# An encoder block on eight cores: half of the FF1 product behind the mixing half, by seven quarter products

**Profile.** The page is one execution under the profiler, slowest core; times in us unless marked ns, Lnnn a source line. Parts: engine busy times, 40 slices in busy tenths (PEclk is TensorE's granted clock), DMA queues, the critical chain, the costliest instruction groups (busy, mean ns, idle before and its releaser), DMA issues.

```text
span 2601.9 us, 49262 instructions; the slowest of 8 cores (2577.3 to 2601.9 us)
## 1 busy us (share of the span) xinstructions
PE 2460.0 (95%) x15276; PEld 1209.8 (46%) x15276; DVE 1676.6 (64%) x2871; ACT 1135.6 (44%) x2051; POOL 826.5 (32%) x971
## 2 busy tenths in 40 slices
PE   3566999999999999999999999989999999999998
PEld 2333455555555555555554554433444444444443
DVE  3554676777777777767677666345666666666666
ACT  3553565665666566666656565555010010010110
POOL 1221122222222222222212222243455555555554
PEclk7878999999999999999999999999999999999999
DMA  9573444444544455454554553587444444444452
GB/s 270 153 155 104 110 130 123 132 126 122 133 126 127 118 137 124 116 138 111 138 128 115 128 133 107 158 209 238 165 176 152 190 178 161 179 180 172 167 189 103
DMA packets 275153, 385.19 MB, mean 148 GB/s; under 512 B 140624, under 2 KB 206160, under 8 KB 265808
## 3 DMA queue, kind: packets, MB, share of 16 engines
q1 hardware_dynamic: 234896, 237.57, 29.7%
q0 software_dynamic: 23184, 50.60, 11.0%
q10 hardware_dynamic: 16816, 93.85, 10.0%
HBM read 216.54 MB, written 150.99 MB: 141 GB/s over the span
## 4 chain that ended last, share of the span: by engine, by line
PE 89%; DMA 3%; issue 2%; DVE 2%; ACT 2%; SPq 1%; POOL 0%; DVEq 0%; ACTq 0%; POOLq 0%
PE psum L510 32%; PE psum L580 29%; PE psum L495 8%; PE psum L415 5%; PE psum L424 4%; PE psum L390 4%; PE psum L437 2%; PE psum L447 2%; DMA wsf<-ws_s 1%; DMA hsc<-hst 1%; PE psum L403 1%; PE psum L405 1%; SPq L1365 1%; PE psum L460 1%; DMA w2st<-w_ff 1%
## 5 line engine op out<-in xcount | busy, mean ns | idle before, releaser
L510 PE MATMUL psum<-x1T,w1q 128*128 128x512 bf16 x4096 | 942.6, 381 | 29.4 <-DMA x1T<-x1h 15.0
L510 PEld LDWEIGHTS psum<-x1T,w1q 128*128 128x128 bf16 x4096 | 381.8, 98 | 476.8 <-issue 69.4
L1203 POOL TENSOR_SCALAR stats<-stats 128x1 f32<-128x1 f32 x320 | 105.1, 329 | 1362.6 <-DVE stats L919 432.4
L635 ACT ACTIVATE rl<-psum 128x512 f32<-128x512 f32 x512 | 299.9, 591 | 387.1 <-PE psum L510 377.3
L580 PE MATMUL psum<-w2s,hT 128*128 128x512 bf16 x2048 | 457.9, 379 | 0.0
L805 ACT ACTIVATE x1r<-x1r,stats 128x1024 f32<-128x1024 f32 x62 | 77.1, 1243 | 678.5 <-DVE stats L1144 663.5
L580 PE MATMUL psum<-w2s,hS 128*128 128x512 bf16 x1536 | 347.2, 379 | 0.0
L652 ACT ACTIVATE pT<-sS 128x512 bf16<-128x512 f32 x380 | 231.4, 623 | 237.8 <-DVE sS L835 212.6
L835 DVE SCALAR_TENSOR_TENSOR sS<-psum,biasT 128x512 f32<-128x512 f32 x380 | 252.4, 680 | 119.9 <-PE psum L437 119.7
L580 PEld LDWEIGHTS psum<-w2s,hT 128*128 128x128 bf16 x2048 | 200.4, 98 | 241.6
L1129 DVE SCALAR_TENSOR_TENSOR x1r<-psum,x1r 128x512 f32<-128x512 f32 x320 | 208.6, 685 | 142.7 <-PE psum L580 141.1
(11 more groups left out here) (99 smaller groups left out, 2434.5 us busy)
## 6 DMA issues: line engine op xcount, KB each, us to landing
hsc<-hst SPq DMA_DIRECT2D x256, 256.0 KB, 2.4
hT<-hsc ACTq DMA_DIRECT2D x60, 1024.0 KB, 7.2
ybuf<-x SPq DMA_DIRECT2D x64, 512.0 KB, 4.3
x1s<-ybuf SPq DMA_DIRECT2D x64, 512.0 KB, 2.8
out<-x1r SPq DMA_DIRECT2D x31, 1024.0 KB, 3.9
x1r<-x1s ACTq DMA_DIRECT2D x29, 1024.0 KB, 5.0
xT<-xt POOLq DMA_DIRECT2D x64, 256.0 KB, 4.5
x1h<-ybuf POOLq DMA_DIRECT2D x64, 256.0 KB, 3.8
```

The lines of the kernel that those rows point to most:

```text
L510: ins = e.matmul(psH[u % 2], lhsT=w1q[fc // 4][:, c, (fc % 4) * 128:(fc % 4 + 1) * 128], rhs=x1T[j % 2][:, c, :], start=(c == 0), stop=(c ...
L635: e.activation(out=rl[u % 2], in_=psH[u % 2], func=AF.Relu).then_inc(relu_a, 1)
```

**Old kernel.**

| what | value |
|---|---|
| time, median of 3 runs | 2610.43 us (2605.4 to 2617.1) |
| the profiled execution's own time | 2603.49 us |
| its span, slowest core | 2601.9 us |
| spans of all cores | 2577.3 to 2601.9 us |
| TensorE busy | 2460.0 us (95%) |
| VectorE busy | 1676.6 us (64%) |
| ScalarE busy | 1135.6 us (44%) |
| GpSimd busy | 826.5 us (32%) |
| TensorE's share of the chain that ended last | 89% |

**Reference program.**

```python
def reference(x, w_in, ..., w_out, ln1_g, ln1_b, w_ff1, w_ff2, ln2_g, ln2_b):
    proj = einsum('bsd,de->bse', x, w_in)          # 8 x 8192 x 1024 -> 1792 columns
    q, k, v, gu, gv = split(proj)                  # 512 | 128 | 128 | 512 | 512
    attn = banded_window_attention(q, k, v, sink)  # blocks of 128, three key blocks each
    sgu = chunked_spatial_gating(gelu(gu), gelu(gv), ...)   # chunks of 128 tokens
    mixed = concatenate([rms_norm(attn), rms_norm(sgu)])
    x = layer_norm(ALPHA * x + mixed @ w_out)
    h = square(relu(x @ w_ff1))                    # 1024 -> 4096
    x = layer_norm(ALPHA * x + h @ w_ff2)          # 4096 -> 1024
    return x
```

**Modification.**

`NU` falls from 512 to 256 units, for the first 4096 tokens, spread over the steps at four or five per step (seven in the last three). The other 4096 tokens' FF1 comes after the last step, in four groups of 1024 tokens, 16 parts of 256 features each: 64 "quads", each one 2x2 block product over quarters, done as seven products of four matmuls of 128x512 (Strassen's scheme with Winograd's sums), where four units of eight matmuls stood. VectorE forms the sums of the weight quarters once per part (`a_sum`) and those of the input quarters once per group (`b_sum`); per quad it makes five additions out of PSUM and one square, and ScalarE one copy, three ReLUs and three squares. W_ff1 is read by GpSimd's casting DMAs straight to bfloat16, so the 32 casts go. W_ff2's sums are formed by GpSimd during the quads, stored to DRAM (`w2x`) and read back into the places of W_ff1 as those come free. In the first seven steps q and k/v use two more PSUM banks, and all five programs have a new order of the steps. The diff, cut to its core:

```diff
-THIN = 48
 NPE = 8
-W2_AT = 10
-W2_EVERY = 4
+LATE = 7
+W1AT = {0: (0, 1), 1: (2, 3), 2: (4, 5), 3: (6, 7)}
...
+    NG = max(3, NJ // 4)
+    G0 = NJ // 2 - NG
-    NU = NJ * 32
+    NU = 64 * G0
+    NQ = NG * 16
...
+    def psQ(t):
+        return psH[0] if t < TE else psA
+    def psK(t):
+        return psH[1] if t < TE else psB
...
-            if u0 < NU and not (s == 0 and t < TE + THIN):
-                unit_of[t, s] = u0
-                step_of[u0] = t
-                u0 += 1
+        left = STEPS - t
+        want = LATE if t >= NB else -(-(NU - 3 * LATE - u0) // (left - 3))
+        for s in SLOTS[want]:
+            unit_of[t, s] = u0
+            step_of[u0] = t
+            u0 += 1
+    assert u0 == NU
+    def a_part(p):
+        w, f = w1q[p // 2], (p % 2) * 256
+        return w[:, 0:4, f:f + 128], w[:, 4:8, f:f + 128], w[:, 0:4, f + 128:f + 256], w[:, 4:8, f + 128:f + 256]
+    def a_sums(p):
+        e3 = ext[p // 2][:, p % 2]
+        return e3[:, 0], e3[:, 1], e3[:, 2]
+    def b_part(g):
+        x1, x2 = xS[g % 2]
+        return x1[:, 0:4, :], x2[:, 0:4, :], x1[:, 4:8, :], x2[:, 4:8, :]
...
+            if t > TE:
+                mix(t - 3, 1)
             if t < NB:
                 q_part(t, 0)
-            unit(unit_of.get((t, 0)))
+            if TE < t <= NB:
+                scores(t - 1, 1)
             if t < NB:
                 for ic in range(1, 4):
                     q_part(t, ic)
+            unit(unit_of.get((t, 0)))
+            if 2 <= t < NPE + 2:
+                mix_transpose(t - 2)
             unit(unit_of.get((t, 1)))
-            if t > TE:
-                mix(t - 3, 1)
-            if TE < t <= NB:
-                scores(t - 1, 1)
             unit(unit_of.get((t, 2)))
             if t < NB:
                 kv(t)
...
-            if 2 <= t < NPE + 2:
-                mix_transpose(t - 2)
-            if 1 <= t <= NB:
-                values(t - 1, 0)
-            if 2 <= t <= NB + 1:
-                mix(t - 2, 0)
-            if t < NB:
-                spatial(t)
             unit(unit_of.get((t, 5)))
             unit(unit_of.get((t, 6)))
             if 1 <= t <= NB:
+                values(t - 1, 0)
+            if t < NB:
+                spatial(t)
+            unit(unit_of.get((t, 7)))
+            if 1 <= t <= NB:
                 values(t - 1, 1)
-            unit(unit_of.get((t, 7)))
-        for u in range(U_TAIL, NU):
-            unit(u)
+            if 2 <= t <= NB + 1:
+                mix(t - 2, 0)
+        def quarter(i, z, lhs, rhs, onto=False):
+            for c in range(4):
+                ins = e.matmul(bank(4 * (i % 2) + z), lhsT=lhs[:, c, :], rhs=rhs[:, c, :], start=(c == 0 and not onto),
+                               stop=(c == 3), skip_group_check=onto)
+            ins.then_inc(p_mm, 1)
+        for i in range(NQ):
+            g, p = divmod(i, 16)
+            a11, a12, a21, a22 = a_part(p)
+            s1, s2, s4 = a_sums(p)
+            b11, b12, b21, b22 = b_part(g)
+            t1, t2, t4 = xT124[g % 2]
...
+            quarter(i, 0, a11, b11)
+            if i >= 2:
+                e.wait_ge(ud_d, 5 * (i - 2) + 5)
+            quarter(i, 1, s2, t2)
+            e.wait_ge(y1_a, i + 1)
+            quarter(i, 0, a12, b21, onto=True)
+            quarter(i, 2, a21, b12)
+            quarter(i, 3, s1, t1)
+            e.wait_ge(ud_d, 5 * i + 2)
+            quarter(i, 2, a22, t4, onto=True)
+            e.wait_ge(ud_d, 5 * i + 3)
+            quarter(i, 3, s4, b22, onto=True)
...
-        def w1_cast(k):
...
+        for i in range(NQ):
+            b = 4 * (i % 2)
+            e.wait_ge(p_mm, 7 * i + 1)
+            if i == 0:
+                e.wait_ge(f_mm, NU)
+            else:
+                e.wait_ge(ud_d, 5 * (i - 1) + 1)
+            e.activation(out=y1t, in_=bank(b), func=AF.Copy).then_inc(y1_a, 1)
+            if i:
+                for n, buf, k, tk in ((2, c21, 1, 0), (3, u2t[(i - 1) % 2], 0, 1)):
+                    e.wait_ge(ud_d, 5 * (i - 1) + n + 2)
+                    e.activation(out=buf, in_=buf, func=AF.Relu).then_inc(rq_a, 1)
+                    e.wait_ge(rq_a, 3 * (i - 1) + n)
+                    e.activation(out=h_quad(i - 1, k, tk), in_=buf.rearrange("p (s t) -> p s t", s=2),
+                                 func=AF.Square).then_inc(hq_a, 1)
+            e.wait_ge(p_mm, 7 * i + 3)
+            if i:
+                e.wait_ge(hq_a, 3 * i)
+            e.activation(out=r11, in_=bank(b), func=AF.Relu).then_inc(rq_a, 1)
+            e.wait_ge(rq_a, 3 * i + 1)
+            hq_free(e, i)
+            e.activation(out=h_quad(i, 0, 0), in_=r11.rearrange("p (s t) -> p s t", s=2), func=AF.Square).then_inc(hq_a, 1)
...
+        def a_sum(p):
+            a11, a12, a21, a22 = a_part(p)
+            s1, s2, s4 = a_sums(p)
+            e.wait_ge(f_mm, NU - 32 + 2 * p + 2)
+            if p < 2:
+                e.wait_ge(gv_mm, NB)
+            else:
+                e.wait_ge(mix_mm, 2 * NB)
+            e.tensor_tensor(out=s1, in0=a21, in1=a22, op=ALU.add).then_inc(ws_d, 1)
+            e.wait_ge(ws_d, 4 * p + 1)
+            e.tensor_tensor(out=s2, in0=s1, in1=a11, op=ALU.subtract).then_inc(ws_d, 1)
+            e.tensor_tensor(out=a21, in0=a11, in1=a21, op=ALU.subtract).then_inc(ws_d, 1)
+            e.wait_ge(ws_d, 4 * p + 2)
+            e.tensor_tensor(out=s4, in0=a12, in1=s2, op=ALU.subtract).then_inc(ws_d, 1)
+        def b_sum(g, k):
+            b11, b12, b21, b22 = b_part(g)
+            t1, t2, t4 = xT124[g % 2]
+            if k == 0:
+                e.wait_ge(xS_in[g % 2], 128 * (g // 2 + 1))
+                if g == 0:
+                    e.wait_ge(gv_mm, NB)
+                elif g == 1:
+                    e.wait_ge(mix_mm, 2 * NB)
+                else:
+                    e.wait_ge(p_mm, 7 * 16 * (g - 1))
+            if k in (1, 3):
+                e.wait_ge(bs_d, 4 * g + (k + 1) // 2)
+            o, a, b = ((t1, b12, b11), (t2, b22, t1), (b12, b22, b12), (t4, b21, t2))[k]
+            e.tensor_tensor(out=o, in0=a, in1=b, op=ALU.subtract).then_inc(bs_d, 1)
...
+        for i in range(NQ):
+            g, p = divmod(i, 16)
+            b = 4 * (i % 2)
+            u2 = u2t[i % 2]
+            def add(n, z, src, dst):
+                e.scalar_tensor_tensor(out=dst, in0=bank(b + z), scalar=1.0, in1=src, op0=ALU.mult,
+                                       op1=ALU.add).then_inc(ud_d, 1)
+            e.wait_ge(p_mm, 7 * i + 2)
+            e.wait_ge(y1_a, i + 1)
+            if i >= 2:
+                e.wait_ge(hq_a, 3 * (i - 1))
+            add(1, 1, y1t, u2)
+            e.wait_ge(p_mm, 7 * i + 4)
+            e.wait_ge(ud_d, 5 * i + 1)
+            if i >= 1:
+                e.wait_ge(hq_d, i)
+            add(2, 2, u2, u3)
+            e.wait_ge(p_mm, 7 * i + 5)
+            e.wait_ge(ud_d, 5 * i + 2)
+            add(3, 3, u3, u3)
+            e.wait_ge(p_mm, 7 * i + 6)
+            if i >= 1:
+                e.wait_ge(hq_a, 3 * i - 1)
+            add(4, 2, u2, c21)
+            e.wait_ge(ud_d, 5 * i + 3)
+            hq_free(e, i)
+            r = u3.rearrange("p (s t) -> p s t", s=2)
+            e.scalar_tensor_tensor(out=h_quad(i, 1, 1), in0=r, scalar=0.0, in1=r, op0=ALU.max,
+                                   op1=ALU.mult).then_inc(hq_d, 1)
+            e.wait_ge(p_mm, 7 * i + 7)
+            e.wait_ge(ud_d, 5 * i + 4)
+            add(5, 3, u2, u2)
+            if g == 0 and p + 2 < 16:
+                a_sum(p + 2)
+            if 11 <= p < 15 and g + 1 < NG:
+                b_sum(g + 1, p - 11)
+            if i == NQ - 5:
+                h_sums(0, 0, 5)
...
+        def w1_load(q):
+            wait_w1_place(e, q)
+            for r in range(4):
+                e.dma_start(out=flat2(w1q[q])[:, r * 1024:(r + 1) * 1024], in_=w_ff1[q][:, r * 1024:(r + 1) * 1024]
+                            ).then_inc(w1_in[q], 16)
...
+        for n in range(32):
+            st, o = w2st[n % 2], w2o[n % 2]
+            q11, q12, q21, q22 = st[:, 0, 0], st[:, 0, 1], st[:, 1, 0], st[:, 1, 1]
+            e.wait_ge(w2_in[n % 2], 32 * (n // 2 + 1))
+            if n >= 2:
+                e.wait_ge(w2x_out[n % 2], 16 * (n // 2))
+            for w, a, b, op in ((W12m22, q12, q22, ALU.subtract), (W21m11, q21, q11, ALU.subtract),
+                                (W11p22, q11, q22, ALU.add), (W21p22, q21, q22, ALU.add), (W11p12, q11, q12, ALU.add)):
+                e.tensor_tensor(out=o[:, w - 2], in0=a, in1=b, op=op).then_inc(w2_pool, 1)
```

More of the change, by code:

```diff
@@ L120, in build_nc @@
     w_in_gv = M.tile("w_in_gv", BF16, [8, 512])
-    w_out_bf = M.tile("w_out_bf", BF16, [8, D])
+    IN1 = M.off
+    xT = M.tiles("xT", BF16, [8, 128], 3)
     wsT = M.tile("wsT", BF16, [8, 128])
@@ L164, in build_nc @@
     wsf = M.tile("wsf", F32, [D])
[L169 to L183, removed]
@@ L184, in build_nc @@
-    hT.append(M.tiles("hT0", BF16, [16, 256], 2))
-    hT.append(M.tiles("hT1", BF16, [16, 256], 2))
```

(214 more changed lines are left out.)

406 lines of the change are left out of this document (191 added, 215 removed).

**Estimate beforehand.** The prediction took TensorE to bound the kernel almost everywhere, except at the start. Its terms, 59 + 40 - 30 - 16 = 53 us won, gave 2557 us, with 2490 to 2640 us in 8 of 10 cases.

**After the run.** The kernel now needs 1.3% less time.

The changed kernel takes 2574.85 us in the median, where the kernel before took 2607.91 us in the runs beside it: a ratio of 0.9869, with a 95% interval from 0.9832 to 0.9907. That is 1.3% faster, about 33 us. The profiled execution took 2574.61 us, with a span of 2573.0 us on core 3 (all cores: 2558.9 to 2573.0 us).

What follows compares the result with a forecast made beforehand.

Steps and rivals of the forecast that it cites:

- 256 matmuls fewer at 0.231 us are 59 us off the bound: FF1's 64 quads: 28 matmuls each in place of 32, so 256 go at 0.231 us, 59 us won.
- The start wins 40 us: Start: W_ff1's casts go and q leaves the shared bank; waits of 22.6 and 15.0 us there, 40 us counted as won.
- The steps lose 30 us, since VectorE must be busy 88% of a shorter step: 60 steps: TensorE needs 18.6 us, VectorE 16.3 us, 88%; half a microsecond of stall each, 30 us lost.
- The strong rival: Steps: VectorE and its waits set 20.9 us each, 138 us lost in place of 30, time 2665 us; no own chance given.
- A quad loses 0.25 us at the waits inside it, 16 us in all: 64 quads: accumulations onto a bank wait for VectorE inside the quad, 0.25 us lost in each, 16 us.
- More in the first group, with the weight sums: First group of quads: VectorE's work exceeds 4.1 us per quad because of the weight sums; no size given.
- The seam to FF2 is as before: Passage from the quads to FF2: claimed unchanged, with no gain or loss in the sum.

**Why the prediction came out as it did.**

The kernel became faster by 1.3%, from 2607.91 to 2574.85 us, and the cause is its new start. The kernel before with the new first seven steps alone took 0.9822 of its time, 2563.44 us, no less than the whole change gives. Which part of that start does it (two more PSUM banks, W_ff1 cast on the way in by the DMAs, the new order) was not tried. FF1's seven products, which the change is named for, gave nothing: the changed kernel with plain eight products in their place took 2569.01 us, 0.9846 of the kernel before where seven take 0.9869. The forecast was 2557 us, in a range from 2490 to 2640: the direction and the range held, and 33 of the 53 us forecast came. Within one core the account is 55 us for the matmuls, 45 for the start and 19 for the tail of before, less 21 in the steps, 62 in the quads and 7 in FF2: 29 us. The quads alone were 46 us worse than forecast, and that the sum lies so near is in part luck: the tail, which was not priced, and the steps and the start, which came out better than forecast, gave 33 of them back.

- *256 matmuls fewer at 0.231 us are 59 us off the bound.* Slightly too much. The 0.231 was the units' busy time over their count; FF2, which runs without a wait, shows 1809 matmuls in 390 us, 0.2156 us each, so they are worth 55 us.
- *The start wins 40 us.* Right. The first unit begins 45 us earlier on the slowest core (221.5 to 176.5 us) and 33 to 45 us earlier over all cores. Two waits of TensorE that were counted (22.6 and 15.0 us), for the copy of q out of the shared bank and for the first transposed input, are gone. From 195 to 260 us TensorE is busy 64.04 us in place of 44.28, at a granted clock of 1.00 in place of 0.82.
- *The steps lose 30 us, since VectorE must be busy 88% of a shorter step.* Right in kind, and a little less: a quiet step takes 19.2 to 19.3 us where the matmuls need 18.7 (a step of seven units took 23.92 us, less three units of 1.725), and some 21 us are lost in all, with VectorE busy 84%. That VectorE is the cause is shown for half of it: TensorE's waits there are 10.0 us for VectorE and 7.2 us that the profile does not explain. The strong rival, VectorE setting a step of 20.9 us, did not come about.
- *A quad loses 0.25 us at the waits inside it, 16 us in all.* This is the term that was mis-sized most. The mechanism was right and the size was not: the quads lose 62 us (448.5 us where 64 x 28 matmuls of 0.2156 us are 386). A quiet quad takes 6.61 us for 6.04 us of products: 0.2 us go before the third product, which waits for ScalarE's copy, and 0.39 before the sixth, which waits for an addition. One product of 0.86 us is issued meanwhile, and it does not cover an evacuation of 0.60 or 0.69 us together with the way from TensorE to the other engine and back. That is 37 us over 64 quads. With the third product moved to fifth place, behind the products that the additions read, a quiet quad took 6.04 us and the kernel 2553.17 us, 0.9788 of before.
- *More in the first group, with the weight sums.* Named, and left out of the sum. On the slowest core the first group of 16 quads took 120.5 us and the last 115.6, where the two between took 106.2: 24 us. In the last, VectorE makes FF2's first five sums, 1.2 us each, within one quad, which takes 11.7 us; another quad of 10.4 us stands beside waits for the stores of hidden values; this is read from the trace, and no run took either away. In the first, VectorE's weight sums fall together with GpSimd's sums for W_ff2; with the third product moved, cutting the one or the other short brought that group from 112-122 us to 101-105 or 105-106 us.
- *The seam to FF2 is as before.* Not quite: FF2 takes 789.3 us in place of 781.9, of which 5.6 us are waits at its first tile for weights read back or cast. What was left out on the other side is the tail of before, in which 19 us were lost, 14.0 of them in TensorE's waits for ScalarE's ReLUs, and went away with it.

The lesson in the sum is that the quads were priced from two ends that do not meet: the saving from the matmul count, and the loss from a guess. The trace of before had what was needed. A ReLU out of PSUM there takes 0.59 us on ScalarE and begins 0.53 us after the start of a unit's last matmul (median of 115 for which ScalarE stood waiting), and in the tail TensorE's next matmul starts 0.15 us after its end:

```profile
1707.44 0.58 ACT L635 ACTIVATE rl<-psum 128x512 f32<-128x512 f32 x1
...
1708.17 0.81 PE L510 MATMUL psum<-x1T,w1q 128*128 128x512 bf16 x3 [1.43 <-ACT rl L635]
```

That makes an estimate of 1.27 us from the start of a product's last matmul to that of the matmul that waits for its evacuation. The order of the seven products in the diff shows only one product between each of two producers and its consumer, and a last matmul and one product are 0.22 + 0.86 = 1.08 us: 0.19 us short, where 0.20 was measured. VectorE's additions out of PSUM, 0.69 us, fall short by more.

The busy share of TensorE hid this loss: 62.57 of 65 us in the quads. The Trainium skill says under "Perfetto Trace Analysis", in "Identifying the Most-Contended Engine", that matmul occupancy is a bad measure of how close TensorE is to its limit, because matmuls are pipelined; this case agrees that it misleads, with 276 matmuls in that window where the pace of FF2 would put 301.

**What to carry to other kernels.**

A scheme that saves one product in eight by adding partial sums on other engines can save nothing if TensorE waits inside the group for those sums: write down, for each product that accumulates onto a bank, how many products lie between it and the one whose evacuation it needs, and put the independent ones there. Price such a change by the period of one group, read as the distance between starts in the timeline, and not by busy shares or matmul counts. When a change has several parts, run the humblest alone: here the start alone gave as much as the whole.

**What the runs showed of the hardware.**

Most of VectorE's operations with two inputs in SBUF slow down while GpSimd adds in SBUF, and those with one input in PSUM do not. In the first group of the kernel after, then in a late stretch (1580 to 1640 us) without GpSimd's sums:

```profile
L1284 DVE SCALAR_TENSOR_TENSOR hq<-u 128x512 bf16<-128x512 f32 x14 | 12.6, 898 | 0.0
...
L1261 DVE SCALAR_TENSOR_TENSOR u<-psum,u 128x512 f32<-128x512 f32 x14 | 9.7, 692 | 1.5 <-DVE u L1261 0.2
```
```profile
L1261 DVE SCALAR_TENSOR_TENSOR u<-psum,u 128x512 f32<-128x512 f32 x10 | 6.9, 692 | 1.0
...
L1284 DVE SCALAR_TENSOR_TENSOR hq<-u 128x512 bf16<-128x512 f32 x9 | 6.1, 681 | 0.0
```

The square from SBUF takes 898 ns against 681, the addition out of PSUM 692 in both. The Trainium skill says under "SBUF — State Buffer", in "Who interferes with whom", that a VectorE instruction with two SBUF inputs contends with a GpSimd instruction that reads SBUF, its second input coming through a read interface that the two share; these rows agree. Taken one by one in the first group, the squares that ran wholly beside a sum of GpSimd took 680 to 1201 ns, and the two that ran beside none took 683. One operation does not fit, and no run says why: the first of the four weight sums, which also reads two quarters in SBUF, mostly kept its pace (with the third product moved, 410 ns in the mean, where the third sum took 770). Products of four matmuls that alternate between four banks run at the same pace as accumulations of sixteen, 0.2157 us a matmul (6.04 us for 28), as long as nobody waits.
